# VectorE's addition of an output-projection tile to X, moved to the head of the next step

### Which function is being tuned?

```python
for l in range(DEPTH):
    h = rmsnorm(x, norm_mix[l])
    proj = (h @ w_in[l]).astype(f32)
    ...
    o_a = gated_deltanet(...)      # scan over 8 chunks of 64 tokens
    o_b = diff_attention(...)      # 4 heads, 4 blocks of 128 queries, two softmaxes each
    o_c = rglru_block(...)
    o_d = gla(...)
    mix = jnp.concatenate([o_a, o_b, o_c, o_d], axis=-1).astype(x.dtype)
    x = x + mix @ w_out[l]
    h = rmsnorm(x, norm_ffn[l])
    x = x + (swiglu(...) if l % 2 == 0 else moe_swiglu(...))

# gated_deltanet, per chunk
v_new = u_ - w_ @ state
state = dl_ * state + kd_.T @ v_new
# diff_attention, per head and block
p = softmax(where(mask, q @ k.T + bias, -inf))
attn = p[:, :, 0] - lam * p[:, :, 1]
o = attn @ v
```

### What does the change do?

In an even step n, from 2 on, the addition of the `wc` tile of step n-1 to X is issued on VectorE first, ahead of `scan_out` and the scores, and no longer last, behind `combine` and `gather`. The additions are the same in number and order; the last one, behind the loop, stays. TensorE's and ScalarE's programs are as before.

```diff
             for n in range(H * NT):
                 h, i = n // NT, n % NT
+                if n and n % 2 == 0:
+                    add_part(l, "wc", (n - 1) // 4, (n - 1) // 2 % 2)
                 if n % 2 == 0:
                     scan_out(l, n // 2)
                 elif n // 2 < NC - 1:
@@
                     combine(l, n - 1)
                 if h and i == 1:
                     gather(l, h - 1)
-                if n and n % 2 == 0:
-                    add_part(l, "wc", (n - 1) // 4, (n - 1) // 2 % 2)
             combine(l, H * NT - 1)
             add_part(l, "wc", NT - 1, 1)
```

### What does the profiler show before the change?

The page is one execution under the profiler, slowest core; times in us unless marked ns, Lnnn a source line. Parts: engine busy times, 40 slices in busy tenths (PEclk is TensorE's granted clock), DMA queues, the critical chain, the costliest instruction groups (busy, mean ns, idle before and its releaser), DMA issues.

```text
span 2546.9 us, 37868 instructions
## 1 busy us (share of the span) xinstructions
PE 2340.5 (92%) x13936; PEld 2011.9 (79%) x13937; DVE 1564.8 (61%) x1916; ACT 1147.2 (45%) x1495; POOL 244.7 (10%) x152
## 2 busy tenths in 40 slices
PE   7988988999998988989898998999998999989894
PEld 6767735888886766934788998999898998988893
DVE  2485554444443295464687665544787668878786
ACT  3422224212223413222576554334676557767674
POOL 2534200000001443300100000000000000000001
PEclk9989979999999989989999999999999999999997
DMA  5215393222202322000798775555798788989896
GB/s 177 85 42 204 131 319 145 95 89 97 99 33 84 91 66 83 28 7 8 272 348 294 271 269 194 196 198 203 264 345 296 281 296 296 352 313 348 316 350 232
DMA packets 89737, 497.71 MB, mean 195 GB/s; under 512 B 8960, under 2 KB 9104, under 8 KB 56752
## 3 DMA queue, kind: packets, MB, share of 16 engines
q1 hardware_dynamic: 85440, 481.47, 52.7%
q0 software_dynamic: 2304, 8.39, 0.9%
q10 hardware_dynamic: 1920, 6.82, 0.8%
HBM read 480.13 MB, written 51.45 MB: 209 GB/s over the span
## 4 chain that ended last, share of the span: by engine, by line
issue 51%; PE 37%; DVE 8%; ACT 1%; DMA 1%; POOL 1%; DVEq 0%; POOLq 0%; ACTq 0%
PE ps L691 7%; PE ps L693 7%; PE ps L692 7%; PE ps L1039 5%; PE ps L906 3%; PE ps L889 2%; DVE MIX L1818 1%; PE ps L997 1%; PE ps L677 1%; DVE MIX L1816 0%; DVE X L2159 0%; DVE M L2111 0%; PE ps L742 0%; PE ps L986 0%; PE ps L1014 0%
## 5 line engine op out<-in xcount | busy, mean ns | idle before, releaser
L2172 DVE TENSOR_TENSOR GUR<-REG,GUR 128x2048 fp32r<-128x2048 f32 x246 | 560.4, 2290 | 157.6 <-ACT GUR L1588 146.3
L1588 ACT ACTIVATE GUR<-REG 128x2048 fp32r<-128x2048 f32 x224 | 428.2, 1915 | 111.0 <-PE ps L1172 77.9
L1158 PE MATMUL ps<-M,REG 128*128 128x144 f32 (+2 forms) x2688 | 375.3, 302 | 28.1 <-issue 28.1
L1158 PEld LDWEIGHTS ps<-M,REG 128*128 128x128 f32 x2688 | 372.5, 193 | 28.8 <-issue 28.8
L1190 PE MATMUL ps<-GUR,HTL 128*128 128x256 f32 x1680 | 216.2, 289 | 12.3 <-DVE GUR L2172 12.3
L1623 ACT ACTIVATE REG<-ps 128x208 f32<-128x208 f32 x224 | 77.1, 344 | 320.9 <-PE ps L1158 194.7
L1190 PEld LDWEIGHTS ps<-GUR,HTL 128*128 128x128 f32 x1680 | 210.8, 196 | 13.0 <-issue 13.0
L1207 PE MATMUL ps<-GUR,HTL 128*128 128x512 f32 x840 | 206.0, 399 | 0.0
L2172 DVE TENSOR_TENSOR DR<-REG,DR 128x2048 fp32r<-128x2048 f32 x67 | 153.5, 2291 | 56.9 <-ACT DR L1588 56.9
L1172 PE MATMUL ps<-M,REG 128*128 128x144 f32 (+2 forms) x1344 | 186.0, 299 | 0.0
L1172 PEld LDWEIGHTS ps<-M,REG 128*128 128x128 f32 x1344 | 183.7, 190 | 0.0
(11 more groups left out here) (322 smaller groups left out, 3578.2 us busy)
## 6 DMA issues: line engine op xcount, KB each, us to landing
REG<-in_moe_gu SPq DMA_DIRECT2D x225, 1024.0 KB, 4.8
REG<-in_moe_d SPq DMA_DIRECT2D x112, 1024.0 KB, 6.7
REG<-in_w_in SPq DMA_DIRECT2D x50, 512.0 KB, 3.9
REG<-in_ffn_gu SPq DMA_DIRECT2D x22, 1024.0 KB, 5.1
moe_in<-in_zeros SPq DMA_DIRECT2D x25, 832.0 KB, 23.5
moe_out<-in_zeros SPq DMA_DIRECT2D x16, 832.0 KB, 56.1
REG<-in_ffn_d SPq DMA_DIRECT2D x11, 1024.0 KB, 5.0
REG<-in_w_out SPq DMA_DIRECT2D x4, 2048.0 KB, 10.3
```

Source lines behind the costliest of these rows:

```text
L1158: ins = mm(ps[j][:, 256 * s:256 * s + width], w[:, s, k, :], xet[:, k, 0:width], start=(k == 0), stop=(k == KD - 1))
L1588: fn(dst[:, 0, :], src, ACT.Copy).then_inc(sem("w_high"), 1)
L2172: return v.tensor_tensor(dst, src, high.bitcast(F32), ALU.subtract)
```

### How long did it take before?

| what | value |
|---|---|
| time, median of 3 runs | 2551.84 us (2544.89 to 2558.64) |
| profiled execution, its own time | 2548.71 us |
| its span | 2546.9 us |
| granted TensorE clock, mean | 0.955 |
| PE busy | 2340.5 us (92%) |
| DVE busy | 1564.8 us (61%) |
| ACT busy | 1147.2 us (45%) |
| sixteen steps, first layer, chain from 299.96 us on | to 382.67 us |
| granted clock, 300 to 310 us | 0.83 |

### Faster or slower?

The kernel now needs 0.85% less time.

| what | before | after |
|---|---|---|
| time, median | 2555.61 us (8 runs) | 2529.2 us (8 runs, 2524.29 to 2538.33) |
| ratio, 95% interval | | 0.9915, 0.9893 to 0.9938 |
| profiled execution, its own time | 2548.71 us | 2524.29 us |
| its span | 2546.9 us | 2522.5 us |
| PE busy | 2340.5 us | 2322.0 us |

By the ratio the kernel is 0.85% faster, some 22 us; the medians differ by 26.4 us and the two profiled executions by 24.4 us. The time lies outside the forecast range, and the gain is at least four times the forecast one. VectorE does the same work; TensorE, with the same matmuls, is busy 18.5 us less. That is the first sign that they ran faster, and that the gain isn't waiting time alone.

The account below looks back on a forecast made before the run. In the sixteen steps TensorE and VectorE take turns, with the addition on the path. Gains of 1.65 + 2.0 less 1.0 us make 2.65 us a layer, 5.3 us in both: 2546.5 us, range 2535 to 2556.

Parts of the forecast that it names:

- The addition lies on the path because its bank is claimed: Odd steps: TensorE stands 1.43 us until VectorE's 0.69 us addition ends, as the transposes claim the tile's bank.
- In steps 4, 8 and 12 each addition saves 0.55 us, after 0.15 us given back: Addition falls into VectorE's idle time, scan's subtraction starts 0.15 us late; gain 0.55 us each, 1.65 us a layer.
- Steps 7 and 11 gain 1.5 and 0.5 us by earlier scores: Second scores, their bank freed earlier, run under VectorE's work: 1.5 us in step 7, 0.5 us in step 11.
- Step 2 loses about 1.0 us in each layer to X's load: Addition can't start before X's load lands at 302.4; scan's subtraction 1.6 us late, about 1.0 us lost a layer.
- In steps 6, 10 and 14 the addition costs what it saves: A gather that waits for TensorE comes right ahead of the moved addition, so no gain from it there.
- The sum, 5.3 us: Both layers' sixteen steps: 1.65 + 2.0 - 1.0 = 2.65 us a layer, nothing later absorbing it.
- a clock that falls less often: TensorE: a shorter wait could let its clock fall less often, making it faster than the sum; no size given.

### Why the prediction fell short, and what moved the time

The main cause of the measured outcome: two steps behind each tile of the output projection, the transposes (in steps 3, 5, 9, 13 and 15) or the second scores (in steps 7 and 11) claimed the PSUM bank that the tile had filled, so TensorE stood until VectorE had added the tile to X. Moved to the head of the even step, the addition falls into VectorE's own wait for TensorE, and the bank is free long before it is claimed. In the two profiled executions this takes 9.7 us out of the gaps between the tiles, 3.9 us of it time in which TensorE stood and 5.8 us time of its other matmuls. TensorE now stands 0.69 to 0.92 us instead of 1.43 to 1.51 us in the odd steps up to 13, and its clock falls less often, which takes 13.6 us out of the tiles' own matmuls. Together that is 23.3 us of the 24.4 us by which the two executions differ, and the larger part is matmuls that ran faster.

- *The addition lies on the path because its bank is claimed: right.* With two banks kept for the tiles and every addition left behind the combination of the two softmaxes, the kernel took 2523.54 us against 2549.99 us, and the transposes started 0.02 us after the addition instead of after its end.
- *In steps 4, 8 and 12 each addition saves 0.55 us, after 0.15 us given back: nearly right.* The gaps before the tiles of steps 5, 9 and 13 shrank by 4.3 us for six of them, 0.72 us each. The subtraction of the scan started 0.71 us after the tile's end in the changed kernel and 0.67 us in the one before: 0.04 us given back, not 0.15. VectorE starts it 0.61 us after the addition's start, although the addition's record lasts 0.69 us.
- *Steps 7 and 11 gain 1.5 and 0.5 us by earlier scores: right in kind, too small.* They gained 2.25 and 1.05 us a layer. Each step has two score products of two records each. The claim on the bank had parted them: in step 7 the first took 1.12 us and the second, behind the wait and at the lower clock, 2.07 us more. With the bank free all four records take 1.13 us, so the two products run side by side and the second costs nothing of its own. The forecast of 1.5 and 0.5 us had the second scores start earlier but didn't count that.
- *Step 2 loses about 1.0 us in each layer to X's load: right.* VectorE stood 2.58 us for the load in the first layer, and the gap before the tile of step 3 grew by 0.7 us; in the second layer it grew by 1.3 us. With step 2's addition alone put back, both gaps were 5.05 us again.
- *In steps 6, 10 and 14 the addition costs what it saves: near.* Steps 6 and 10 are those ahead of the two gains above; behind step 14 the gap shrank by 0.3 to 0.4 us where nothing was expected.
- *The sum, 5.3 us: the step that failed.* It took the tile's matmuls as 5.29 us whatever came before them, and named a clock that falls less often as a possibility without putting a number on it, so the sum held this term at nothing. It measured 13.6 us. The terms of the gaps were too small as well, 5.3 us where 9.7 us were measured, but with them alone mended the forecast would have been about 2542 us, inside its range. The trace before had a number to offer: the first tile of the first layer ran in 3.70 us, those behind a wait of 1.43 us or more in 5.15 to 5.92 us. Fourteen tiles with up to 1.6 us each are an upside of over 20 us, four times the sum. In the profile the granted clock of the steps rose from 0.81 (300 to 383 us) to 0.93 (300 to 370 us).

Three lines of the timeline before bear on this: the first tile, and the first scores of step 7 with the second ones behind the wait.

```profile
297.12 3.70 PE L1039 MATMUL ps<-REG,MIX 128*128 128x512 f32 x8
...
325.42 1.12 PE L1014 MATMUL ps<-M 32*128 32x512 f32 x2
328.02 2.07 PE L1014 MATMUL ps<-M 32*128 32x512 f32 x2 [1.48 <-DVE X L2159]
```

That the clock pays by itself was shown with nothing moved: with matmuls of no use in TensorE's waits, the tiles all took 3.60 us and the kernel took 0.9958 of the time before (0.9937 to 0.9979), although the filler lengthened the gaps by 14.5 us. The Trainium skill, "TensorE: Matmul & The Clock Gate", section "HAM oscillation — how this bites in real kernels", describes a matmul kernel in which TensorE falls back to its half clock in the wait ahead of every group of matmuls and starts each group slowly. The trace before agrees in kind, with a tile partly at the half clock in each of the fourteen odd steps from 3 on. That page's case has waits of several microseconds for DMA; here the waits ahead of those tiles were 1.43 to 2.47 us, for VectorE.

What stays open is which tiles fall. With the wait lengthened again to 1.4 us in the changed kernel (2544.3 us), the tiles gave back 7.2 us of the 13.6 and not all. With the addition of step 2 alone put back, a wait of 1.43 us was followed by a tile of 3.60 us in one layer and by one of 5.30 us in the other, in the same execution. In step 15 of the changed kernel a wait of 2.26 us was followed by a tile of 3.60 us in the first layer, and one of 2.25 us by a tile of 5.30 us in the second. So shorter waits made falls rarer over fourteen tiles, but no wait that was measured decides a single one; and each of these sums of tiles comes from one profiled execution.

### What carries over to other kernels?

Where TensorE waits for an engine that has read an old bank, look at who claims that bank next: reading it earlier, in a wait that the reader has anyway, or giving it to a later product takes the wait away without removing work. Price a wait on TensorE twice, as its length and as what the matmuls behind it may lose at the lower clock. Look also at whether the claim parts two products that would run side by side. When the same group of matmuls has two durations in the trace, the difference times the number of groups is the bound that belongs in the range.

### What did the runs show of the hardware?

- A tile's eight matmul records take 3.60 us at full clock. In step 3 of the kernel before they took 5.29 us: the granted clock was 1.00 from 305 to 306 us, 0.50 from 307 to 309 us and 1.00 again from 310 us on. That is 1.69 us lost behind a wait of 1.43 us, more than the wait itself.
- The two score products of a step, of 32 rows each, run at the same time when nothing parts them: two records of one took 1.12 us, the four of both 1.13 us.
- The fall isn't set by the wait alone. In the changed kernel the identical steps of the two layers differ: 3.60 us for the tiles of steps 11 and 15 in the first and 5.30 us in the second, with waits of 0.76 and 0.75 us before the tile of step 11 and of 2.26 and 2.25 us before that of step 15. The Trainium skill, "TensorE: Matmul & The Clock Gate", section "What's actually happening", says that the number of matmuls at the low clock varies from run to run for one kernel. The runs agree: the mean granted clock of the changed kernel lay between 0.957 and 0.962 in its eight runs, and was lowest in the slowest one (2538.33 us).
- The work behind the steps of the second layer, the same in all kernels, took 1382.6 us in the kernel before (1164.3 to 2546.9 us) and 1383.1 us in the changed one, but 1396.0 us in the profiled execution with step 2's addition put back. The difference of about 13 us is more than half of the gain under study, and the reason to add up the changed stretch itself rather than to compare single totals. The rows of its main part, changed kernel and that one, show a granted clock of 0.98 and 0.97.

```profile
1475.00:2475.00 1000.00, 947.79 (x6658) 908.07 (x6657) 711.60 (x662) 606.81 (x687) 0.00 (x0) 0.98 0.79 284
```

```profile
1471.00:2471.00 1000.00, 940.13 (x6592) 901.56 (x6591) 702.87 (x654) 598.59 (x681) 0.00 (x0) 0.97 0.77 280
```
